# Norms in steps of a token tile and column half, products by token tile, the crowded-expert search over four experts

## The chip, the core and the metric

The kernel runs on one core of a Trainium2 chip. The metric is the time of one execution on the device, in microseconds (us).

## What is computed

Two transformer blocks over 256 tokens of width 1024, in float32. The first has two kinds of attention and a gated feed-forward network (FFN, hidden width 2816). The second has two layers, each a hybrid mixer (windowed attention, a retention in both directions, a gated merge, an output product), a layer norm, and then an FFN (layer 0) or a mixture of experts (layer 1) with another norm:

```
for layer in range(2):
    mix = hybrid_mixer(x, w_in[layer], ...)          # proj = x @ w_in, width 4864
    x = layer_norm(DEEPNORM_ALPHA * x + mix, ln1_g[layer], ln1_b[layer])
    ffn = swiglu(x, w1, w3, w2) if layer == 0 else moe_swiglu(x, router_w, router_b, w1, w3, w2)
    x = layer_norm(DEEPNORM_ALPHA * x + ffn, ln2_g[layer], ln2_b[layer])
```

The mixture has 8 experts of hidden width 1408; each token goes to the best two.

## The kernel before

Tokens are two tiles of 128 (`t` = 0, 1). Each float32 matrix product is three passes of TensorE (PE): both operands are split into a rounded part (`hi`) and the rest (`lo`). ScalarE (ACT) writes `w_hi` of a weight unit (128x2048, L520), VectorE (DVE) then `w_lo` (L890), and PE uses them. A unit is 1 MB; a ring of three places holds raw, hi and lo, so unit u+3 can be split only when PE has counted `unit_used` for unit u (`split_next`). Products go to PSUM banks 0 and 1 in turn; `evacuated` tells PE that a bank is free. Engines run their own instructions in program order, and all of them walk one handwritten list of tasks in the mixer (`ORDER2`); what an engine waits for holds up everything behind it on that engine.

A norm (`norm(n)`, L905 on DVE) takes for each tile the sum with the product before it, statistics (L903, L915, L920), waits for ACT's square root (L543), scales the rows (L926, or L928 and L929); PE transposes them (`turn_rows`, L1563), ACT and DVE take the transposes apart into `xt_hi` (L536) and `xt_lo` (L939). DVE does the statistics of both tiles, then the rows of both, then the four `xt_lo`. ACT reaches the roots only after the splits that stand before `norm` in its program; it first fetches the table of its function (ACT_TABLE_LOAD, L532). PE has the 16 transposes of `turn_rows` before any product on the new rows.

An FFN is 11 pairs: gate and up products for two tiles of hidden columns, silu and product with the hidden rows on ACT and DVE (L657 to L1137), then down products into banks 2 to 5, which zero products open (L1738) and close (L1742).

A mixer has units 0 to 26: 0 and 1 queries, 2 keys and values, 3 and 4 retention queries and keys (product with still weights, 256 columns a time), then pairs of wide units: 5 and 6 `vr`, 7 to 10 `sg` (evacuated by Silu), 11 to 18 gates, 19 to 22 the two output projections, 23 to 26 `w_out`. A wide unit (`wide_unit`) holds half the depth for 512 columns: 24 products of 512 columns, tile 0's and then tile 1's. The second unit of a pair ends the sums. `out_unit` on DVE adds them to `x` (L1304); before the last pair's sum it has the split of unit 28 (`split_next(U + 25)`) and the first statistics in its program.

The experts (L1529 to L1531 on `xg`, `h_m`) run one after the other; each has places for 128 tokens (`SLOTS`), and up to three spill passes follow for experts with more. Expert 0 on DVE also holds the search for crowded experts (`find_spills`, L1398 to L1420) and the picking of their tokens (`pick_spills`, L1425 to L1428), between `take_hidden(1)` and two splits and `gate_up(2)` (L1446). PE's `tell_spills` (L2065) is in expert 1. In this run one spill pass is made, and the second is passed over by a branch. After the passes zero products close the banks (L2084), and DVE adds them to `x` inside the last norm (L1519), then SP stores two tiles.

## Time and profile before

| | us |
|---|---|
| median of 3 runs | 1545.66 (1543.61 to 1546.42) |
| the profiled execution | 1545.3 |
| its span | 1543.4 |
| PE / DVE / ACT busy in it | 1413.3 / 1022.8 / 820.4 |
| from product end to product start at norm 2 (FFN 1 to mixer 0) | 364.3 to 379.3 |
| the same at norm 3 (mixer 0 to FFN 2) | 584.6 to 596.4 |
| experts, the spill pass with them | 1051 to 1524 |

The profiled execution took 1.9 us more than its span and is 0.4 us under the median. Rows read "start, duration, engine, line, operation, written<-read"; in brackets stands how long the engine had been idle and what ended it. The granted clock of TensorE is 1.00 at 2.4 GHz and 0.50 at 1.2 GHz; a stretch between has had both.

### The profile page before, as it was taken

Reading aid. Unit: us, or ns where it says so; the run is one execution under the profiler, and the core shown is the slowest. Engines: PE = TensorE matmul, PEld = TensorE weight load, DVE = VectorE, ACT = ScalarE, POOL = GpSimd, SP = SyncE. Lnnn points to the kernel's source line nnn. Section 1 sums busy time; section 2 is a strip of 40 time slices with the busy share of each in tenths; the row PEclk is TensorE's granted clock in tenths of the full one; section 3 lists DMA queues with packets and bytes.
Section 4 is the critical chain, followed back from the end, with each engine's and each line's share of the span. In section 5 each row is a group of like instructions: output and inputs, shape, how many; then the busy total and the mean of one; then the engine's idle time right before and its main releaser. Section 6 shows DMA issues by size and latency. Waiting matters only on the chain.

```text
span 1543.4 us, 20470 instructions
## 1 busy us (share of the span) xinstructions
PE 1413.3 (92%) x8149; PEld 1241.6 (80%) x8149; DVE 1022.8 (66%) x1018; ACT 820.4 (53%) x821; POOL 45.5 (3%) x54
## 2 busy tenths in 40 slices
PE   6976899997999987999979999859899999999994
PEld 6976899996988867999968888648788888888783
DVE  5684645556446776545564567666888888888877
ACT  6553454443654433554436544325567677767763
POOL 1000000001000000000000000000100000000000
PEclk9987999998999998999979999869999999999997
DMA  9530566565355344665653543457899999999983
GB/s 278 173 122 15 163 175 192 178 190 141 125 169 161 116 137 137 190 191 173 182 168 109 165 151 116 137 187 258 308 310 352 359 366 344 347 362 365 357 280 112
DMA packets 242921, 322.57 MB, mean 209 GB/s; under 512 B 10656, under 2 KB 145952, under 8 KB 242720
## 3 DMA queue, kind: packets, MB, share of 16 engines
q1 hardware_dynamic: 237984, 304.72, 59.9%
q0 software_dynamic: 4864, 16.84, 3.7%
q8 instruction: 50, 0.82, 0.2%
q14 instruction: 23, 0.19, 0.0%
HBM read 319.42 MB, written 2.10 MB: 208 GB/s over the span
## 4 chain that ended last, share of the span: by engine, by line
PE 82%; DVE 13%; ACT 4%; issue 2%; DMA 0%; SPq 0%; DVEq 0%; ACTq 0%
PE ps L1529 22%; PE ps L1530 21%; PE ps L1531 21%; PE ps L1729 3%; PE ps L1730 3%; PE ps L1731 3%; DVE w_lo L1389 1%; DVE w_lo L890 1%; DVE small L903 1%; PE ps L1815 1%; ACT w_hi L520 1%; PE ps L1834 1%; DVE x L928 1%; DVE x L929 1%; PE ps L1999 1%
## 5 line engine op out<-in xcount | busy, mean ns | idle before, releaser
L890 DVE TENSOR_TENSOR w_lo<-raw,w_hi 128x2048 fp32r<-128x2048 f32 x138 | 315.7, 2291 | 253.7 <-ACT w_hi L520 253.7
L520 ACT ACTIVATE w_hi<-raw 128x2048 fp32r<-128x2048 f32 x138 | 263.1, 1908 | 189.1 <-PE ps L1531 126.7
L1529 PE MATMUL ps<-xt_hi,w_hi 128*128 128x256 f32 x912 | 263.6, 289 | 3.4 <-DVE xt_lo L939 2.7
L1530 PE MATMUL ps<-xt_lo,w_hi 128*128 128x256 f32 x912 | 262.4, 288 | 0.0
L1531 PE MATMUL ps<-xt_hi,w_lo 128*128 128x256 f32 x912 | 262.0, 287 | 0.0
L1529 PEld LDWEIGHTS ps<-xt_hi,w_hi 128*128 128x128 f32 x912 | 179.5, 197 | 7.3 <-issue 5.4
L1530 PEld LDWEIGHTS ps<-xt_lo,w_hi 128*128 128x128 f32 x912 | 179.6, 197 | 0.8
L1531 PEld LDWEIGHTS ps<-xt_hi,w_lo 128*128 128x128 f32 x912 | 179.3, 197 | 0.0
L1529 PE MATMUL ps<-w_hi,xt_hi 128*128 128x512 f32 (+2 forms) x448 | 162.7, 363 | 4.6 <-DVE xt_lo L899 3.1
L1389 DVE TENSOR_TENSOR w_lo<-raw,w_hi 128x2048 fp32r<-128x2048 f32 (+1 forms) x67 | 148.1, 2217 | 28.0 <-ACT w_hi L806 27.8
L1530 PE MATMUL ps<-w_lo,xt_hi 128*128 128x512 f32 (+2 forms) x448 | 160.2, 358 | 0.0
L1531 PE MATMUL ps<-w_hi,xt_lo 128*128 128x512 f32 (+2 forms) x448 | 159.9, 357 | 0.0
L806 ACT ACTIVATE w_hi<-raw 128x2048 fp32r<-128x2048 f32 (+1 forms) x67 | 124.6, 1860 | 42.3 <-PE ps L1531 41.7
L1389 DVE TENSOR_TENSOR w_lo<-scr,w_hi 128x1536 fp32r<-128x1536 f32 (+1 forms) x55 | 108.1, 1978 | 37.0 <-ACT w_hi L806 37.0
L1529 PE MATMUL ps<-w_hi,xg_hi 128*128 128x512 f32 (+1 forms) x324 | 124.1, 383 | 1.4 <-DVE xg_lo L1394 1.4
L806 ACT ACTIVATE w_hi<-scr 128x1536 fp32r<-128x1536 f32 (+1 forms) x55 | 91.7, 1667 | 58.9 <-PE ps L1531 58.6
L1530 PE MATMUL ps<-w_lo,xg_hi 128*128 128x512 f32 (+1 forms) x324 | 122.5, 378 | 0.0
L1531 PE MATMUL ps<-w_hi,xg_lo 128*128 128x512 f32 (+1 forms) x324 | 122.4, 378 | 0.0
L1529 PEld LDWEIGHTS ps<-w_hi,xt_hi 128*128 128x128 f32 x448 | 86.6, 193 | 19.6 <-issue 4.7
L1531 PEld LDWEIGHTS ps<-w_hi,xt_lo 128*128 128x128 f32 x448 | 86.6, 193 | 12.2
L1530 PEld LDWEIGHTS ps<-w_lo,xt_hi 128*128 128x128 f32 x448 | 86.5, 193 | 11.0
L657 ACT ACTIVATE scr<-ps 128x256 f32<-128x256 f32 x44 | 16.9, 385 | 121.4 <-PE ps L1531 121.4
(379 smaller groups left out, 2562.5 us busy)
## 6 DMA issues: line engine op xcount, KB each, us to landing
raw<-in_moe_w_dram SPq DMA_DIRECT2D x150, 512.0 KB, 5.8
raw<-in_w_in_dram SPq DMA_DIRECT2D x99, 512.0 KB, 4.7
scr<-in_moe_w_dram SPq DMA_DIRECT2D x92, 512.0 KB, 6.9
raw<-in_ffn_w_dram SPq DMA_DIRECT2D x66, 512.0 KB, 4.2
scr<-in_moe_w_dram SPq DMA_DIRECT2D x54, 384.0 KB, 5.0
raw<-in_w_gate_dram SPq DMA_DIRECT2D x22, 512.0 KB, 4.1
raw<-in_w_up_dram SPq DMA_DIRECT2D x22, 512.0 KB, 5.2
raw<-in_w_down_dram SPq DMA_DIRECT2D x22, 512.0 KB, 4.3
```

The costliest lines, as they stand in the source:

```text
L520: A_(w_hi[:, slot, :], raw[:, slot, :], ACT.Copy).then_inc(hi_ready, 1)
L657: A_(silu_t[:, j, :], ps[:, (s0[1] + j) % 2, 0:T], ACT.Silu).then_inc(silu_ready, 1)
L806: A_(wh_moe[s][:, 0:width], raw_moe[k][:, 0:width], ACT.Copy).then_inc(hi_ready, 1)
L890: TTo(w_lo[:, slot, :], raw[:, slot, :], w_hi[:, slot, :].bitcast(F32), ALU.subtract).then_inc(lo_ready, 1)
L903: return nc.vector.bn_stats(stats[:, t, c, :], x[:, t, c * 512:(c + 1) * 512])
L1389: TTo(wl_moe[s][:, 0:width], raw_moe[m % RAW_MOE][:, 0:width], wh_moe[s][:, 0:width].bitcast(F32), ALU.subtract).then_inc(lo_ready, 1)
L1529: MM(dst, a_hi, b_hi, start=start, stop=False)
L1530: MM(dst, a_hi, b_lo, start=False, stop=False)
L1531: return MM(dst, a_lo, b_hi, start=False, stop=stop)
L1729: MM(dst, h_hi_t[:, j, tok], w_hi[:, s, w], start=False, stop=False)
L1730: MM(dst, h_hi_t[:, j, tok], w_lo[:, s, w], start=False, stop=False)
L1731: last = MM(dst, h_lo_t[:, j, tok], w_hi[:, s, w], start=False, stop=False)
```

## The change

- Norm: DVE works tile 0's sum, statistics and rows, then tile 1's sum and statistics, then tile 0's `xt_lo`, then tile 1's rows, then its `xt_lo`. Rows are written and told in column halves; `turn_rows` waits for each half. ACT takes tile 0's transposes apart before tile 1's root.
- FFN: the zero products are gone (start and stop flags take their place). The last pair waits for both hidden tiles, then does all down products of tile 0, tells DVE, and then those of tile 1.
- Mixer: the units are laid out anew. 0 and 1 are now the first `sg` pair, wide and done by tile (`by_rows`: tile 0 with both units, then tile 1; `unit_used` of both only in tile 1), 2 and 3 queries, 4 keys and values, 5 and 6 retention, 7 and 8 `vr`; `ORDER2` follows. Units 25 and 26 are done by tile too. `out_unit` on DVE and ACT is as before.
- Experts: `find_spills` is cut in two; expert 0 has the first part, 1 the second (`sum_spills`), 2 `pick_spills`, 3 `tell_spills` and `place_spills`.
- Sum: DVE adds the eight experts' banks to `x` ahead of the spill branch, and a spill pass's own banks after it; the closing zero products are gone. The output is stored in four pieces.

```
-ORDER2 = [("unit", 0), ("unit", 1), ("log_decay", 0), ("unit", 2), ("gqa_s", 0), ("unit", 3), ("unit", 4),
-          ("gqa_t", 0), ("unit", 5), ("decay", 3), ("unit", 6), ("gqa_s", 1), ("gqa_pv", 0), ("unit", 7), ("unit", 8),
-          ("gqa_t", 1), ("unit", 9), ("unit", 10), ("gqa_pv", 1), ("gqa_rows", 0), ("unit", 11), ("gqa_out", 0),
+ORDER2 = [("unit", 0), ("unit", 1), ("unit", 2), ("unit", 3), ("log_decay", 0), ("unit", 4), ("gqa_s", 0), ("unit", 5),
+          ("decay", 3), ("unit", 6), ("gqa_t", 0), ("unit", 7), ("gqa_s", 1), ("gqa_pv", 0), ("unit", 8), ("unit", 9),
+          ("gqa_t", 1), ("unit", 10), ("gqa_pv", 1), ("gqa_rows", 0), ("unit", 11), ("gqa_out", 0),
...
+MIX_COLS = [1792, 1792, 0, 256, 512, 768, 1024, 1280, 1280] + [2304 + (n - 9) // 2 * 512 for n in range(9, 19)]
+PAIRS = [0, 7, 9, 11, 13, 15, 17, 23, 25]
...
                     A_(rstd[:, t:t + 1], ms[:, t:t + 1], ACT.Sqrt).then_inc(rstd_ready, 1)
-                if turned:
-                    for t in range(TT):
+                    if turned:
                         for half in range(2):
...
+                        if n == 8:
                             A_(vr[:, t, :], src, ACT.Copy).then_inc(done[t], 1)
                         else:
-                            A_(sg[:, (n - 8) // 2, t, :], src, ACT.Silu).then_inc(done[t], 1)
+                            A_(sg[:, n // 10, t, :], src, ACT.Silu).then_inc(done[t], 1)
                 def unit(n):
                     src = ps[:, (Q + n) % 2, :]
                     two = src.rearrange("p (t c) -> p t c", t=2)
-                    if n in (6, 8, 10):
+                    if n in (1, 8, 10):
                         evac_wide(n)
                     else:
                         act.wait_ge(unit_used, U + n + 1)
                     done = evacuated[(Q + n) % 2]
-                    if n < 2:
-                        A_(qaT[:, 2 * n:2 * n + 2, :], two, ACT.Copy).then_inc(done, 1)
-                    elif n == 2:
+                    if n in (2, 3):
+                        A_(qaT[:, 2 * n - 4:2 * n - 2, :], two, ACT.Copy).then_inc(done, 1)
+                    elif n == 4:
                         for half in range(2):
                             for head in range(2):
                                 A_(kaT[64 * half:64 * half + 64, head, :], src[64 * head:64 * head + 64, 0:T], ACT.Copy)
                         A_(va, src[:, T:2 * T].rearrange("p (t c) -> p t c", t=2), ACT.Copy).then_inc(done, 1)
...
-                for t in range(TT):
+                def tail(t):
+                    halves = [slice(0, 512), slice(512, D)]
                     dve.wait_ge(rstd_ready, 2 * n + t + 1)
...
-                        STT(x[:, t, :], x[:, t, :], rstd[:, t:t + 1], gb[:, 1, :], ALU.mult, ALU.add).then_inc(rows_ready, 1)
-                dve.wait_ge(rows_ready, 2 * (n + 1))
+                        for c in halves:
+                            last = STT(x[:, t, c], x[:, t, c], mv[:, t, 0:1], gb[:, 0, c], ALU.subtract, ALU.mult)
+                        link(last)
+                        for c in halves:
+                            STT(x[:, t, c], x[:, t, c], rstd[:, t:t + 1], gb[:, 1, c], ALU.mult, ALU.add).then_inc(rows_ready, 1)
+                def lows(t):
+                    for half in range(2):
+                        dve.wait_ge(xt_hi_ready, 4 * n + 2 * t + half + 1)
+                        k, s = slice(4 * half, 4 * half + 4), slice(t * P, (t + 1) * P)
+                        TTo(xt_lo[:, k, s], ps[:, 2 + 2 * t + half, :].rearrange("p (k s) -> p k s", k=4),
+                            xt_hi[:, k, s].bitcast(F32), ALU.subtract).then_inc(xt_ready, 1)
+                head(0)
+                dve.wait_ge(gb_landed, 16 * (n + 1 + max(n - 1, 0)))
+                tail(0)
+                head(1)
+                if turned:
+                    lows(0)
+                tail(1)
+                if turned:
+                    lows(1)
+                dve.wait_ge(rows_ready, 4 * (n + 1))
...
                 def tile(t):
-                    dve.wait_ge(acc_done, n + 1)
+                    if t:
+                        dve.wait_ge(unit_used, U_MIX[n])
+                    else:
...
                     last = STT(spill_on[:, k, :], spill_tmp[:, a, :], k + 1.0, spill_tmp[:, 0, :], ALU.is_equal, ALU.mult)
+                link(last)
+            def sum_spills():
...
                 take_hidden(1)
-                if e == 0:
-                    find_spills()
-                    pick_spills()
+                if e < 3:
+                    (find_spills, sum_spills, pick_spills)[e]()
                 split_moe(m + 13)
...
+            def add_moe(count, alpha):
+                dve.wait_ge(ev("scattered"), count)
+                for t in range(TT):
+                    v = x[:, t, :].rearrange("p (c n) -> p c n", c=2)
+                    STT(v, v, alpha, ps[:, 4 + 2 * t:6 + 2 * t, :], ALU.mult, ALU.add).then_inc(ev("added"), 1)
+                dve.wait_ge(ev("added"), 2 * count)
             def spilled(k):
                 n = dve.value_load(spill[0:1, k:k + 1], min_val=0, max_val=T)
                 with dve.If(n > SLOTS):
                     expert(EXPERTS + k)
+                    add_moe(k + 2, 1.0)
                     if k + 1 < SPILLS:
                         spilled(k + 1)
             dve.wait_ge(ev("spill_ready"), 1)
+            add_moe(1, ALPHA)
             spilled(0)
-            def add_moe(t):
-                dve.wait_ge(ev("moe_done"), 1)
-                v = x[:, t, :].rearrange("p (c n) -> p c n", c=2)
-                link(STT(v, v, ALPHA, ps[:, 4 + 2 * t:6 + 2 * t, :], ALU.mult, ALU.add))
-            norm(6, turned=False, ready=add_moe)
+            norm(6, turned=False)
...
-                if fresh is not None:
-                    clear_acc()
                 s = (s0[0] + 2) % RING
                 pe.wait_ge(lo_ready, u + 3)
-                for j in range(2):
...
+                def down(j, t):
+                    tok = slice(t * P, (t + 1) * P)
+                    for c in range(2):
+                        w = slice(j * 1024 + c * 512, j * 1024 + (c + 1) * 512)
+                        last = product(ps[:, 2 + 2 * t + c, :], h_hi_t[:, j, tok], h_lo_t[:, j, tok], w_hi[:, s, w], w_lo[:, s, w],
+                                       fresh is not None and j == 0, closes and j == 1)
+                    return last
+                if closes:
+                    for j in range(2):
+                        pe.wait_ge(evacuated[(s0[1] + j) % 2], half_q[j] + 1)
...
-                for b in range(4):
-                    last = MM(ps[:, 2 + b, :], zeros[:, 0:P], zeros[:, :], start=False, stop=True)
-                last.then_inc(acc_done, 1)
+                        for j in range(2):
+                            last = down(j, t)
+                        if t == 0:
+                            last.then_inc(acc_done, 1)
+                    last.then_inc(unit_used, 1)
+                else:
+                    for j in range(2):
+                        pe.wait_ge(evacuated[(s0[1] + j) % 2], half_q[j] + 1)
+                        for t in range(TT):
+                            last = down(j, t)
+                    last.then_inc(unit_used, 1)
...
+                with pe.Fori(1, pairs - 1) as i:
                     ffn_pair(u0 + i * 3, (u0, q0), [i + (q0 + j) // 2 for j in range(2)])
-                close_acc()
+                ffn_pair(u0 + 3 * (pairs - 1), (u0, q0), [pairs - 1 + (q0 + j) // 2 for j in range(2)], closes=True)
...
+                def wide_part(n, part, t):
                     u, q = U + n, Q + n - part
                     pe.wait_ge(lo_ready, u + 1)
+                    if part == 0:
+                        wait_evacuated(pe, q + t - 2)
+                    return tokens_still(u % RING, t, ps[:, (q + t) % 2, :], k0=4 * part, nk=4, step=512, width=512,
+                                        start=part == 0, stop=part == 1)
+                def wide_unit(n, part):
                     for t in range(TT):
-                        if part == 0:
-                            wait_evacuated(pe, q + t - 2)
-                        last = tokens_still(u % RING, t, ps[:, (q + t) % 2, :], k0=4 * part, nk=4, step=512, width=512,
-                                            start=part == 0, stop=part == 1)
+                        last = wide_part(n, part, t)
...
+                def by_rows(n, fresh=None):
+                    for t in range(TT):
+                        for part in range(2):
+                            if fresh is not None:
+                                pe.wait_ge(xt_ready, 4 * fresh + 2 * t + part + 1)
+                            last = wide_part(n + part, part, t)
+                            if part and t == 0:
+                                last.then_inc(ev("first_rows"), 1)
+                            if t:
+                                last.then_inc(unit_used, 1)
...
-                    if n >= 5:
-                        wide_unit(n, (n - 5) % 2)
+                    if n == 0:
+                        by_rows(0, fresh=2 + 2 * l)
+                    if n < 2:
+                        return
+                    if n >= 7:
+                        wide_unit(n, 0 if n in PAIRS else 1)
                         return
...
                         pe.wait_ge(ev("merged_xt"), 4 * l + 4)
-                    wide_unit(23 + n, n % 2)
+                    if n < 2:
+                        wide_unit(23 + n, n % 2)
+                    elif n == 2:
+                        by_rows(25)
...
                 pe.wait_ge(pick_ready, e + 1)
                 for t in range(TT):
                     tok, v, dst = slice(t * P, (t + 1) * P), slice(c * 512, c * 512 + 512), ps[:, 4 + 2 * t + c, :]
-                    MM(dst, pick_now[e % 2][:, tok], y_hi[:, v], start=False, stop=False)
-                    last = MM(dst, pick_now[e % 2][:, tok], y_lo[:, v], start=False, stop=False)
+                    MM(dst, pick_now[e % 2][:, tok], y_hi[:, v], start=e >= EXPERTS, stop=False)
+                    last = MM(dst, pick_now[e % 2][:, tok], y_lo[:, v], start=False, stop=stop)
                 return last
```

## Rows read from the trace of the kernel before

**Rows 1.** The page, part 1: busy time of PE
```profile
PE 1413.3 (92%) x8149; PEld 1241.6 (80%) x8149; DVE 1022.8 (66%) x1018; ACT 820.4 (53%) x821; POOL 45.5 (3%) x54
```
**Rows 2.** Timeline, last FFN pair and norm 2: start, us, engine, line, operation
```profile
358.81 0.40 PE L1729 MATMUL ps<-w_hi,h_hi_t 128*128 128x512 f32 x1
...
360.33 0.43 DVE L1137 TENSOR_TENSOR h_lo_t<-scr,h_hi_t 128x256 fp32r<-128x256 f32 x1 [0.48 <-ACT h_hi_t L659]
...
364.28 1.07 PE L1742 MATMUL ps<-zeros 128*128 128x512 f32 x4
...
364.48 1.91 ACT L520 ACTIVATE w_hi<-raw 128x2048 fp32r<-128x2048 f32 x1 [2.37 <-PE ps L1731]
365.38 1.22 DVE L1147 SCALAR_TENSOR_TENSOR x<-x,ps 128x1024 f32<-128x1024 f32 x1 [0.95 <-PE ps L1742]
...
374.02 1.97 PE L1563 MATMUL ps<-const,x 128*128 128x128 f32 x8 [8.68 <-DVE x L929]
...
379.35 0.55 PE L1529 MATMUL ps<-xt_hi,w_hi 128*128 128x256 f32 x1 [0.65 <-DVE xt_lo L939]
```
**Rows 3.** Granted clock (after POOL) of the stretch behind a 2.1 us wait of PE
```profile
401.20:418.50 17.30, 15.20 (x113) 14.49 (x114) 7.92 (x12) 10.77 (x26) 0.00 (x0) 0.90 0.25 84
```
**Rows 4.** Timeline, last units of mixer 0 and norm 3
```profile
573.80 1.92 ACT L520 ACTIVATE w_hi<-raw 128x2048 fp32r<-128x2048 f32 x1 [3.52 <-PE ps L1531]
...
579.26 1.92 ACT L520 ACTIVATE w_hi<-raw 128x2048 fp32r<-128x2048 f32 x1 [3.55 <-PE ps L1531]
...
584.74 0.69 DVE L1304 SCALAR_TENSOR_TENSOR x<-x,ps 128x512 f32<-128x512 f32 x1
...
596.47 0.69 DVE L939 TENSOR_TENSOR xt_lo<-ps,xt_hi 128x512 fp32r<-128x512 f32 x1 [0.16 <-ACT xt_hi L536]
```
**Rows 5.** Chain that ended last, PE in mixer 0: start, us, what
```profile
431.31 2.03 PE ps L1798 x16
433.34 3.71 PE ps L1815 x32
```
**Rows 6.** Timeline of DVE and ACT, second attention group of mixer 0
```profile
433.85 2.29 DVE L890 TENSOR_TENSOR w_lo<-raw,w_hi 128x2048 fp32r<-128x2048 f32 x1 [2.48 <-ACT w_hi L520]
...
441.57 0.51 ACT L741 ACTIVATE scr<-scr,small 128x256 f32<-128x256 f32 x1 [7.83 <-DVE small L1211]
...
447.54 1.28 ACT L690 ACT_TABLE_LOAD   x1
448.84 1.09 ACT L690 ACTIVATE scr<-ps 128x512 f32<-128x512 f32 x2
```
**Rows 7.** Timeline, spill search in expert 0, and the same place in expert 1
```profile
1081.47 0.16 DVE L1398 TENSOR_SCALAR scr<-scr 128x8 f32<-128x8 f32 x1
...
1084.86 0.16 DVE L1425 COPY scr<-const 128x3 f32<-128x3 f32 x1
...
1091.84 0.77 PE L1529 MATMUL ps<-w_hi,h_hi_m 128*128 128x512 f32 x1 [5.29 <-DVE const L1446]
...
1097.34 1.49 ACT L806 ACTIVATE w_hi<-scr 128x1536 fp32r<-128x1536 f32 x1 [9.16 <-PE ps L1531]
...
1146.32 0.61 DVE L1446 SCALAR_TENSOR_TENSOR const<-ps,slot_of,scr 128x384 f32<-128x384 f32 x1
...
1147.08 0.47 PE L1529 MATMUL ps<-mt_hi,h_hi_m 128*128 128x512 f32 x1
```
**Rows 8.** Timeline of PE, first product or transpose behind three waits
```profile
172.19 3.53 PE L1563 MATMUL ps<-const,scr 128*128 128x128 f32 x16 [4.87 <-DVE scr L926]
...
544.37 0.50 PE L1529 MATMUL ps<-w_hi,mt_hi 128*128 128x512 f32 x1 [1.41 <-DVE mt_lo L899]
...
967.14 0.65 PE L1529 MATMUL ps<-w_hi,mt_hi 128*128 128x512 f32 x1 [1.41 <-DVE mt_lo L899]
```
**Rows 9.** Timeline, the end
```profile
1526.94 2.08 PE L2084 MATMUL ps<-zeros 128*128 128x512 f32 x4 [3.30 <-issue]
...
1529.06 1.22 DVE L1519 SCALAR_TENSOR_TENSOR x<-x,ps 128x1024 f32<-128x1024 f32 x1 [4.48 <-PE ps L2084]
```

More of the change, by code:

```diff
@@ L903, in part_stats, with norm, head @@
                 return nc.vector.bn_stats(stats[:, t, c, :], x[:, t, c * 512:(c + 1) * 512])
-            def norm(n, rms=False, turned=True, ready=None, begun=0, between=None, after=None):
-                for t in range(TT):
+            def norm(n, rms=False, turned=True, ready=None, begun=0, after=None):
+                def head(t):
                     if ready is not None:
@@ L932, in norm @@
-                if between is not None:
-                    between()
-                if turned:
-                    for t in range(TT):
-                        for half in range(2):
-                            dve.wait_ge(xt_hi_ready, 4 * n + 2 * t + half + 1)
-                            k, s = slice(4 * half, 4 * half + 4), slice(t * P, (t + 1) * P)
-                            TTo(xt_lo[:, k, s], ps[:, 2 + 2 * t + half, :].rearrange("p (k s) -> p k s", k=4),
-                                xt_hi[:, k, s].bitcast(F32), ALU.subtract).then_inc(xt_ready, 1)
+                        for c in halves:
+                            STT(normed[:, t, c], x[:, t, c], rstd[:, t:t + 1], gb[:, 0, c], ALU.mult, ALU.mult).then_inc(rows_ready, 1)
+                    else:
+                        for c in halves:
+                            last = STT(x[:, t, c], x[:, t, c], mv[:, t, 0:1], gb[:, 0, c], ALU.subtract, ALU.mult)
+                        link(last)
+                        for c in halves:
+                            STT(x[:, t, c], x[:, t, c], rstd[:, t:t + 1], gb[:, 1, c], ALU.mult, ALU.add).then_inc(rows_ready, 1)
@@ new lines, in lows @@
+                def lows(t):
+                    for half in range(2):
+                        dve.wait_ge(xt_hi_ready, 4 * n + 2 * t + half + 1)
[4 more added lines that the diff above has]
+                dve.wait_ge(gb_landed, 16 * (n + 1 + max(n - 1, 0)))
@@ L1732, in ffn_pair @@
-                last.then_inc(unit_used, 1)
-            def clear_acc():
-                pe.wait_ge(zeroed, 1)
-                for b in range(4):
-                    MM(ps[:, 2 + b, :], zeros[:, 0:P], zeros[:, :], start=True, stop=False)
-            def close_acc():
-                for b in range(4):
-                    last = MM(ps[:, 2 + b, :], zeros[:, 0:P], zeros[:, :], start=False, stop=True)
-                last.then_inc(acc_done, 1)
+                def down(j, t):
[5 more added lines that the diff above has]
+                    return last
@@ L1783, in unit @@
                         for c in range(2):
-                            dst = ps[:, q % 2, c * 256:(c + 1) * 256]
-                            last = weights_still(s, c * P, dst, fresh=2 + 2 * l if n == 0 else None)
+                            last = weights_still(s, c * P, ps[:, q % 2, c * 256:(c + 1) * 256])
                     last.then_inc(unit_used, 1)
                 def gqa_s(g):
-                    for q in range(3):
+                    for q in (2, 3, 4):
                         wait_evacuated(pe, Q + q)
@@ L1825, in ret_s @@
                     n = 8 * l + h
-                    for q in (3, 4):
+                    for q in (5, 6):
                         wait_evacuated(pe, Q + q)
@@ L1838, in ret_pv @@
                     n = 8 * l + h
-                    for q in (5, 6):
+                    for q in (7, 8):
                         wait_evacuated(pe, Q + q)
@@ L2082, in _ @@
             spilled(0)
-            for b in range(4):
-                last = MM(ps[:, 4 + b, :], zeros[:, 0:P], zeros[:, :], start=False, stop=True)
-            last.then_inc(ev("moe_done"), 1)
 _INS = ["x", "attn_norm_g", "w_in", "diff_q_norm_g", "diff_k_norm_g", "lambda_q1", "lambda_k1", "lambda_q2",
```

75 lines of the change are left out of this document (34 added, 41 removed).

## The prediction

> **What bounds the kernel now.** I read the page's engine table first: PE is busy 1413 us of 1543 [rows 1], and nearly all its work stays. Only its idle time, its clock and the few removed products can move the time. The chain that ended last runs through PE except at the norms, at the spill search and at the end; so the timeline there tells what each step is worth. At norm 2 the chain is: last product, zero products (end 365.35), DVE's sum (365.38), statistics (to 368.35), rows, transposes (374.02), first product (379.35) [rows 2]. At norm 3 DVE starts its last sum at 584.74, when PE is just done, and the last `xt_lo` starts at 596.47 [rows 4]. In expert 0 PE waits 5.29 us for DVE [rows 7]. Times below are made against the profiled execution, 1545.3 (span 1543.4 and 1.9 around it); the median is 0.4 above it, so nothing is corrected.
>
> Halves cost DVE nothing: two statistics over 512 columns end 1.29 us after the first starts, as long as one operation over 1024. What matters is whose turn it is on each queue. PE has all 16 transposes ahead of the first product, before and after, so tile 0's early rows do not let its products start early; tile 1's rows still set the start, and in the new order tile 0's two `xt_lo` (1.3) and a wait for the root (0.3) stand ahead of them on DVE, while the old order hid both.
>
> **Norm 1** (W_o to FFN 1). FFN products take 256 tokens at once, so they need all of `xt`, and an earlier tile 0 is worth nothing by itself. DVE: +0.3 root, +1.4 `xt_lo` of tile 0, +0.8 because these wait for ACT; half rows and the shorter row of transposes take back 1.5. Sum **+1.0**.
>
> **Opening zeros.** Four products of 0.23 for each FFN: **-1.8** in all. The closing four are in the next step.
>
> **Last FFN pair, norms 2 and 4.** Before, the last down products of hidden tile 0 start at 358.81 while DVE still makes the other half, done at 360.33+0.43=360.76 [rows 2]. Now all wait for that: PE stands 2.0 us, and ends its 24 products at 360.8+5.5=366.3 instead of 364.4. DVE could start the sum at 364.45 (0.9 earlier; its split ends there) and has its variance at 367.4. But ACT's root stands behind the split that waits for this unit: before 364.48+1.91, table 1.28 (as in rows 6), fetch 0.2, so 367.9, in time for 368.35. Now 366.3+1.9+1.3+0.2=369.7. DVE goes on at 370.0: reciprocal 0.2, two halves 1.3, first half 0.7, rows at 372.1; second half 0.6; tile 1's sum and statistics 3.0, 375.7; two `xt_lo` 1.3, 377.0; rows 0.2+1.3+0.7, 379.2. Eight transposes (1.97 in rows 2, the last 0.2 of it overlaps) give 381.0 against 379.35: +1.65. Does a 2.0 us wait also lower the clock? It is nearest to the 2.1 us wait at 401.2, behind which the stretch of 17.3 us was granted 0.90 [rows 3], that is 3.5 us at 1.2 GHz and 1.7 lost; so I add 1.8: +3.45. Twice: **+6.9** (between +3.3 and +7.5).
>
> **Mixer start.** Units 0 and 1 as 48 products of 512 columns (0.233 each) instead of 96 of 256 (0.120): -0.3. But `unit_used` of unit 0 now comes at three quarters of the pair. From there ACT has unit 3's split 1.9, Silu's table 1.3 and the first Silu 0.6 before PE may have the bank for unit 2; PE has 2.8 us of products left. PE waits 3.9-2.8=+1.1. Rows 6 show a table load (447.54, 1.28) and Silu directly at its end, 448.84. The Trainium skill (ScalarE: Activation LUTs, "What ACT_TABLE_LOAD costs") adds a drain of about 1.38 us to the 1.28 us load; by it this wait would be 1.4 longer in each mixer. The row has no such gap, and the sum goes by the row.
>
> **`vr` behind the attention's exponentials.** This is the largest step. Before, both units of `vr` and their evacuation are over before `gqa_s(1)`. Now unit 7 is before it, unit 8 after it, and unit 9 follows unit 8 at once and needs unit 7's bank. On ACT the copy of `vr` stands behind the exponentials of `gqa_s(1)`. Let the score products start at s. PE: 2.03 scores, 3.71 probabilities by values [rows 5], unit 8 in 5.6 (one unit is 579.26-573.80=5.46 from release to release [rows 4]): s+11.3. ACT splits unit 10, released at s, until s+1.95; DVE splits it and comes to its maximum 441.57-433.85=7.7 after the split's start at s+2.0 [rows 6]: s+9.7. Eight exponentials of 0.51 from 441.57: s+13.9; first copy 0.6: s+14.5. PE waits 3.1, between full units, longer than the 2.1 us case, so the clock goes too, +1.8. For each mixer -0.3+1.1+3.1+1.8=5.7; two: **+11.4** (between +6 and +14).
>
> **Units 25 and 26, norms 3 and 5.** By tile, the first rows come 2.7 us earlier, but DVE cannot take them: in its program the split of unit 28 stands ahead. That needs ACT's half, which needs unit 25's place, freed at 579.2 before, now 2.7 later (12 products). In rows 4 the chain 579.26, 1.92, 2.29, statistics 1.3, sum at 584.74 has no slack at all, so the sum starts at 587.45. Then statistics 1.85, root 0.3, rows of tile 0 with 0.2+1.3+1.3, 592.4; tile 1's 1.8; `xt_lo` 1.3; rows 0.2+1.3+0.7, 597.7; transposes, ACT and DVE bring the third `xt_lo` to 600.3 against 596.47. **+3.9** each, +7.8; norm 5 passes it on to the routing.
>
> **Spill search.** Removed: 5.3 of waiting, and the slow clock behind it: 12 products from 1091.84 to the release at 1097.34 took 5.5 for 3.1, so 2.4. Added: the same operations, 5.2 in all from 1081.47 to the end of `pick_spills` [rows 7], of which 1.5 in expert 0, 1.95 in expert 1 and 1.8, from 1084.86, in expert 2, at a place without slack: in expert 1 `gate_up(2)` ends at 1146.93 and PE starts at 1147.08. So 5.3 come back. Three waits of 1.5 to 2.0 lie between those of 1.41 (the product behind one takes 0.50 us, behind its twin in the other mixer 0.65: kept and lost [rows 8]) and 2.1 (lost); I take one loss of 2.4. Sum **0.0** (-2.4 to +4.8).
>
> **End.** PE's branch pause of 3.30 and four slow zero products of 2.08 go [rows 9], 5.4. But DVE's own branch now lies behind its sum; rows show only that it fits in 4.48 idle us. I price it as PE's, 3.3 (0 to 4.4). Roots now waited for +0.6, a last store that waits for half an operation less -0.6: **-2.1** (-5.4 to -1). The first sum ahead of the spill pass is covered: DVE is idle 6.7 us there.
>
> **Sum.** 1.0-1.8+6.9+11.4+7.8+0.0-2.1=+23.2, so **1568.5**.
>
> **The rivals.** *Waits without the clock:* PE waits as computed, but 2.0 to 3.1 us are too short to lower its clock: -3.6-3.6-2.4, 1559. For it: a 4.87 us wait at norm 1 kept the clock (16 transposes behind it in 3.53 us, 0.22 each, against 0.25 at norm 2) [rows 8]. Against: rows 3. *Clock lost everywhere,* also at norm 1 and each search step: +1.8+4.8, 1575. *Faster:* a single mechanism, at the queues of ACT and DVE: the copies and splits that I see as blocking are ready early, so tile 0's rows flow through as soon as PE frees them. It holds if the split of unit 28 has 2.7 us of slack and the root 1.5. Norms 3 and 5 then give -1.5 each, norms 2 and 4 -0.6, the `vr` and Silu waits nothing: 1.0-1.8-1.2-0.6-3.0-2.4-2.1=-10.1, 1535. Against it stands 584.74 at zero slack and the fixed order on ACT. *The split of the search is all that counts*, the new waits being mostly eaten by later slack: about 1546. Against it: PE is busy 92%, so a wait behind it finds little slack to be made up from.
>
> **How the numbers follow.** Forecast 1568.5: 0.50; without the clock, 1559: 0.20; clock everywhere, 1575: 0.14; faster, 1535: 0.11; no change, 1546: 0.05. The range leaves out the last two and a little at the top: 1552 to 1578. This kernel's measurement tells about 0.2% (3.1 us) from no change. Faster 0.12, same 0.05, slower 0.83.
>
> **What would show it.** In the trace after: PE idle about 2 us ahead of the last pair's down products in both FFNs; ACT_TABLE_LOAD for the root near 368, DVE idle ahead of tile 0's rows; PE idle 1.1 us ahead of unit 2 and 3 us ahead of unit 9, released by ACT's copy of `vr`; first `w_out` sum of the last pair 2.8 us after PE's last product; waits of 1.5 to 2 us in experts 0, 1, 2. The forecast is wrong if PE starts its products after norm 3 no later than 12 us after its last one, or unit 9 follows unit 8 without a wait.

## The result and the profile after

The changed kernel takes 1565.08 us, the median of 4 runs (1563.56 to 1568.14), against 1545.35 before (four runs, the three of the table above and one more): a ratio of 1.0133, 95% interval 1.012 to 1.0147. It is slower by 1.3%; the forecast was 1568.5. The profiled execution took 1568.1 us, with a span of 1566.3, 22.9 more than before.

The span can be laid out by stretches of PE, from its last product of one stage to its first of the next. The forecast of each is the sum of the terms of the prediction that fall into it.

| stretch | before | after | forecast | measured |
|---|---|---|---|---|
| start to last product of W_o | 167.32 | 166.41 | 0 | -0.91 |
| norm 1 | 9.20 | 10.11 | +1.0 | +0.91 |
| FFN 1 to the last gate and up product | 182.45 | 183.75 | -0.9 | +1.30 |
| last pair's down products and norm 2 | 20.38 | 24.03 | +3.45 | +3.65 |
| mixer 0 | 205.24 | 212.20 | +5.7 | +6.96 |
| norm 3 | 11.86 | 16.04 | +3.9 | +4.18 |
| FFN 2 to the last gate and up product | 184.94 | 184.14 | -0.9 | -0.80 |
| last pair's down products and norm 4 | 20.38 | 24.04 | +3.45 | +3.66 |
| mixer 1 | 208.36 | 212.54 | +5.7 | +4.18 |
| norm 5 | 12.64 | 16.81 | +3.9 | +4.17 |
| routing | 28.21 | 28.30 | 0 | +0.09 |
| experts and spill pass | 472.66 | 471.33 | 0.0 | -1.33 |
| end | 19.78 | 16.65 | -2.1 | -3.13 |
| sum | 1543.4 | 1566.3 | +23.2 | +22.9 |

PE is busy 2.7 us less than in [rows 1], so on balance all that was lost is time in which it stands. The zero products that are gone had taken about 6 us, so the work that stayed takes some 3 us more: more of it runs at the lower clock, as the sections below show.

```profile
PE 1410.6 (90%) x8129; PEld 1237.2 (79%) x8129; DVE 1027.7 (66%) x1044; ACT 822.3 (53%) x823; POOL 40.1 (3%) x54
```

The timeline of the last pair and norm 2, to be read against [rows 2]: PE waits 1.93 us for the second half of the hidden rows, ACT's last split follows PE's last product, the table load and the root follow that, and DVE, which has tile 0's variance long before, idles 3.39 us for the root. Then come the transposes of tile 0, a wait of 5.08 us, those of tile 1, and only then the first product.

```profile
362.20 0.52 PE L1556 MATMUL ps<-w_hi,h_hi_t 128*128 128x512 f32 x1 [1.93 <-DVE h_lo_t L1154]
366.81 1.22 DVE L1167 SCALAR_TENSOR_TENSOR x<-x,ps 128x1024 f32<-128x1024 f32 x1 [1.09 <-PE ps L1558]
369.56 1.91 ACT L526 ACTIVATE w_hi<-raw 128x2048 fp32r<-128x2048 f32 x1 [6.16 <-PE ps L1558]
371.48 1.28 ACT L538 ACT_TABLE_LOAD   x1
372.89 0.19 ACT L549 ACTIVATE small<-small 128x1 f32<-128x1 f32 x1
373.18 0.16 DVE L928 RECIPROCAL small<-small 128x1 f32<-128x1 f32 x1 [3.39 <-ACT small L549]
...
375.63 1.97 PE L1591 MATMUL ps<-const,x 128*128 128x128 f32 x8 [6.11 <-DVE x L937]
...
382.68 1.97 PE L1591 MATMUL ps<-const,x 128*128 128x128 f32 x8 [5.08 <-DVE x L937]
...
384.30 0.78 PE L1556 MATMUL ps<-w_hi,xt_hi 128*128 128x512 f32 x1
```

Mixer 0, the wait ahead of unit 2 and that ahead of unit 9. The second is the `vr` step: ACT has exponentials from 452.25 on, and copies `vr` (L693, 456.30) right behind them.

```profile
397.81 0.36 PE L1556 MATMUL ps<-xt_hi,w_hi 128*128 128x256 f32 x1 [1.37 <-ACT scr L695]
...
452.25 0.51 ACT L746 ACTIVATE scr<-scr,small 128x256 f32<-128x256 f32 x1 [7.75 <-DVE small L1231]
...
456.30 1.05 ACT L693 ACTIVATE scr<-ps 128x512 f32<-128x512 f32 x2
...
457.02 0.47 PE L1556 MATMUL ps<-w_hi,xt_hi 128*128 128x512 f32 x1 [3.27 <-ACT scr L693]
```

Norm 3, to be read against [rows 4]: PE's last product ends at 596.50, DVE splits unit 28 at 595.84 and comes to its sum at 599.36, 2.86 us behind PE, where it was 0.16 behind.

```profile
595.84 2.29 DVE L895 TENSOR_TENSOR w_lo<-raw,w_hi 128x2048 fp32r<-128x2048 f32 x1 [5.89 <-ACT w_hi L526]
...
599.36 0.69 DVE L1324 SCALAR_TENSOR_TENSOR x<-x,ps 128x512 f32<-128x512 f32 x1
...
604.00 1.97 PE L1591 MATMUL ps<-const,x 128*128 128x128 f32 x8 [7.51 <-DVE x L937]
...
609.92 1.97 PE L1591 MATMUL ps<-const,x 128*128 128x128 f32 x8 [3.95 <-DVE x L937]
...
612.54 0.55 PE L1556 MATMUL ps<-xt_hi,w_hi 128*128 128x256 f32 x1 [0.65 <-DVE xt_lo L943]
```

The three parts of the search, where [rows 7] have one wait of 5.29, and the end, where the branch on DVE costs 0.90 us between the sums and the statistics:

```profile
1117.52 0.47 PE L1556 MATMUL ps<-w_hi,h_hi_m 128*128 128x512 f32 x1 [1.64 <-DVE const L1470]
...
1169.86 0.47 PE L1556 MATMUL ps<-mt_hi,h_hi_m 128*128 128x512 f32 x1 [2.04 <-DVE const L1470]
...
1222.08 0.46 PE L1556 MATMUL ps<-w_hi,h_hi_m 128*128 128x512 f32 x1 [1.90 <-DVE const L1470]
...
1550.56 2.34 DVE L1534 SCALAR_TENSOR_TENSOR x<-x,ps 128x1024 f32<-128x1024 f32 x2
1553.80 1.29 DVE L908 BATCH_NORM_STATS2 small<-x 128x6 f32<-128x512 f32 x2 [0.90 <-DVE x L1534]
```

### The profile page after: what moved, and what is told of

The parts are those of the page before. It is cut to its first block, busy times and chain, and to the rows that moved or that the text cites. A ratio compares the mean times of both kernels' runs of the same rounds, so it can differ in the third digit from the quotient of the medians.

```text
span 1566.3 us, 20473 instructions
## 1 busy us (share of the span) xinstructions
PE 1410.6 (90%) x8129; PEld 1237.2 (79%) x8129; DVE 1027.7 (66%) x1044; ACT 822.3 (53%) x823; POOL 40.1 (3%) x54
## 4 chain that ended last, share of the span: by engine, by line
PE 78%; DVE 14%; ACT 5%; issue 2%; DMA 1%; SPq 0%; DVEq 0%; ACTq 0%
PE ps L1556 24%; PE ps L1557 23%; PE ps L1558 23%; DVE w_lo L1409 2%; ACT w_hi L526 1%; DVE x L934 1%; PE ps L1882 1%; DVE small L908 1%; DVE x L937 1%; DVE w_lo L895 1%; ACT w_hi L811 1%; PE ps L2050 1%; DMA raw<-in_w_in_dram 1%; PE ps L1999 1%; PE ps L1591 1%
```

## The experiments

Each is the changed kernel with the edit shown. Since the clock moves whole medians by some microseconds (below), the verdicts rest on the stretches of the trace, and the medians stand beside them.

**The changed kernel again, as the measure.** No edit.

> The changed kernel once more, unedited, as the measure for the others of this call and for how far the clock alone moves its stretches. Waits of PE at norms, mixers, pairs and the search stay as they were to 0.1 us (1.93, 6.1 and 5.08, 1.37, 3.27, 7.5 and 3.95, 1.6 to 2.0); the stretches between them move by 1.7 to 2.6 us each where the clock falls or not behind a wait. Median 1565, within 2.

Median 1568.31 (1564.53 to 1570.79), ratio 1.016 (1.0142 to 1.0179): 3.2 above the first median, where I had allowed 2. From norm 1 on PE's waits are the same to 0.04 us. Behind the first 1.93 us wait the clock held this time. The windows over the 24 down products, with the granted clock behind POOL, show what a fall costs there (7.32 against 5.73 us, 1.6). The changed kernel, then its second profile:

```profile
362.20:369.52 7.32, 7.32 (x24) 5.57 (x24) 4.94 (x5) 1.20 (x1) 0.00 (x0) 0.77 0.69 224
```
```profile
362.40:368.13 5.73, 5.72 (x24) 4.40 (x24) 4.46 (x4) 1.20 (x1) 0.00 (x0) 1.00 0.59 183
```

**Units 25 and 26 as wide units again.**

```
-                    if n < 2:
-                        wide_unit(23 + n, n % 2)
-                    elif n == 2:
-                        by_rows(25)
+                    wide_unit(23 + n, n % 2)
```

> The changed kernel with one part undone: units 25 and 26 are done as wide units again (all of 25, then all of 26). The order of the norm stays new. Theory (the freed place): by tile, unit 25's place comes free 2.7 us later, and with it ACT's and DVE's split of unit 28, behind which DVE's last sum stands. Then DVE's first last-pair sum starts 0.15 us behind PE's last product again, where it now starts 2.86 us behind, and from PE's last product to the first product of FFN 2 it is 13.3 us where it was 16.04, at norm 5 to the router 14.1 where it was 16.81; the whole 5.4 us faster than the changed kernel, some 1560. Rival (the new order of the norm is the cause): both stretches stay within 0.5 us of 16.04 and 16.81.

Norm 3 took 13.34, norm 5 14.09; median 1560.88 (1552.44 to 1568.14). PE's last product ended at 595.55, and DVE's sum started 0.16 us behind it. The freed place is the cause of these 2.7 us at each norm; the rival is out as their cause (it holds for the other 1.6, see the old order of the norm).

```profile
592.18 2.29 DVE L895 TENSOR_TENSOR w_lo<-raw,w_hi 128x2048 fp32r<-128x2048 f32 x1 [3.15 <-ACT w_hi L526]
594.39 1.28 DVE L908 BATCH_NORM_STATS2 small<-x 128x6 f32<-128x512 f32 x2
595.71 0.69 DVE L1324 SCALAR_TENSOR_TENSOR x<-x,ps 128x512 f32<-128x512 f32 x1
```

**The split of unit 28 behind the norm.** On DVE, `out_unit(2)` leaves out its `split_next`, and norms 3 and 5 end with it:

```
-                    if n < 3:
+                    if n < 2:
                         split_next(U + 23 + n)
...
                 if after is not None:
+                    if n in (3, 5):
+                        split_next(after - 1)
                     split_next(after)
```

> Units 25 and 26 by tile as in the changed kernel, but on DVE the split of unit 28 stands behind norm 3 and norm 5 and no longer ahead of the last sums. Theory: the sum of tile 0 may then start as soon as PE tells its rows, 2.75 us ahead of PE's last product, and its variance is there before PE's end; the next to be late is ACT, whose root stands behind the split of unit 29, which waits for PE's last product: root at about +2.1 us behind it where it is now at +4.74. So norm 3 takes 13.4 us in place of 16.04, norm 5 14.2; the whole 5.2 us faster. Rival: the split is not what holds the sum, nothing changes. Second rival: the gain is all of 5.6 us per norm (the sum 5.6 us earlier, nothing on ACT).

Norm 3 took 13.31, norm 5 14.07; median 1559.04 (1553.68 to 1563.79). DVE sums tile 0 at 592.00, 5.31 us ahead of PE's end at 597.31 (I had said 2.75: at this place by_rows tells tile 0 half a pair early, that is 24 products), has its variance at 593.85, and then idles 5.78 us for the root, which ACT gives only behind its split of unit 29. The next to be late is ACT, as the theory had it.

```profile
599.62 0.16 DVE L928 RECIPROCAL small<-small 128x1 f32<-128x1 f32 x1 [5.78 <-ACT small L549]
```
```profile
597.43 1.91 ACT L526 ACTIVATE w_hi<-raw 128x2048 fp32r<-128x2048 f32 x1 [0.80 <-PE ps L1560]
599.25 0.19 ACT L538 ACTIVATE small<-const 128x1 f32<-128x1 f32 x1
599.34 0.19 ACT L549 ACTIVATE small<-small 128x1 f32<-128x1 f32 x1
```

**The last FFN pair by hidden tile.**

```
                     for j in range(2):
                         pe.wait_ge(evacuated[(s0[1] + j) % 2], half_q[j] + 1)
-                    for t in range(TT):
-                        for j in range(2):
+                        for t in range(TT):
                             last = down(j, t)
-                        if t == 0:
-                            last.then_inc(acc_done, 1)
+                            if j == 1 and t == 0:
+                                last.then_inc(acc_done, 1)
```

> The last FFN pair goes by hidden tile again (both token tiles of hidden tile 0, then of hidden tile 1) and waits for each hidden tile by itself; DVE is still told of tile 0's sums ahead of tile 1's. No zero products, new norm. Theory: the 1.93 us wait goes, and with it the low clock behind it (7.32 us for 24 products, 5.5 at full clock). From the last gate and up product to the first product of the mixer it is 24.0 us now, and becomes 24.0-1.9-1.8=20.3; twice, so 7.4 us faster, 1557.7. Rival (a short wait does not set the clock): -1.9 each, 3.8 in all. Rival (ACT's root is late by its own table load and split, whatever the pair does): the gain is taken up by a longer wait for the root, 0 to 1.

From the last gate and up product to the mixer 20.24 in place of 24.03, and 20.25 at norm 4; median 1560.51 (1559.04 to 1563.75). The down products took 5.47 us without a wait. The rival of the late root is out with this order of the norm. What the edit gains depends on the clock: 3.8 us against a pair where it fell, and 2.2 against one where it held (22.43 at norm 2 of the changed kernel's second profile).

**`vr`'s first copy ahead of the exponentials.** On ACT alone (`evac_wide` gets the list of tiles):

```
-                    if n in (1, 8, 10):
-                        evac_wide(n)
+                    if n in (1, 8, 10):
+                        evac_wide(n, range(1, TT) if n == 8 else range(TT))
...
                 def gqa_s(g):
+                    if g:
+                        evac_wide(8, [0])
                     act.wait_ge(ev("g_max"), 2 * l + g + 1)
```

> On ACT alone: the copy of tile 0 of vr (unit 8) is put ahead of the exponentials of the second attention group, that of tile 1 stays behind them. PE's order is not touched. Theory: unit 9 finds its bank free when unit 8 ends; the 3.27 us wait ahead of unit 9 goes, and the low clock behind it (34.3 us at 0.95, 1.7 lost): 5.0 per mixer, 10 us faster, 1555. Tile 1's bank is needed 2.8 us later, when the exponentials (4.1 us from s+9.7) are just over. Rival (the attention itself is late, and PE would wait for it a unit later): the wait moves to the transposes behind unit 9, gain under 3 in all.

The wait ahead of unit 9 is gone in both mixers. In its place came one of 0.56 us a half unit later, for the copy of tile 1, which is not quite "just over". Mixer 0 took 210.01, mixer 1 207.00, where they had 212.20 and 212.54: -2.2 and -5.5. Median 1558.12 (1556.72 to 1559.72). In both mixers the clock fell in other work, without a wait: in mixer 0 the 320 products ahead of the 1.41 us wait took 65.83 us in place of 64.24, which took 1.6 of the gain back. Behind the 1.41 us wait it fell in mixer 0 and held in mixer 1, and that is most of the difference between the two. ACT's copy fits ahead of the maximum, which came at 451.6:

```profile
450.44 0.60 ACT L693 ACTIVATE scr<-ps 128x512 f32<-128x512 f32 x1 [6.56 <-PE ps L1560]
451.62 0.51 ACT L748 ACTIVATE scr<-scr,small 128x256 f32<-128x256 f32 x1 [0.59 <-DVE small L1233]
...
456.40 0.47 PE L1558 MATMUL ps<-w_hi,xt_hi 128*128 128x512 f32 x1 [0.56 <-ACT scr L693]
```

**The old order of the norm.**

```
                 head(0)
+                head(1)
                 dve.wait_ge(gb_landed, 16 * (n + 1 + max(n - 1, 0)))
                 tail(0)
-                head(1)
-                if turned:
-                    lows(0)
                 tail(1)
                 if turned:
+                    lows(0)
                     lows(1)
```

and ACT takes both roots before it takes the transposes apart.

> The changed kernel with the old order in every norm, on DVE and ACT: sum and statistics of both tiles, then the rows of both, then all xt_lo; rows are still told by halves, all else is as changed. Theory (the new order pays nothing, since PE has all 16 transposes ahead of the first product, and it puts tile 1's sum, statistics and tile 0's xt_lo between the two tiles' rows): tile 1's sum and statistics (3.0 us) now fit into DVE's wait for ACT's root at norms 2 and 4, so from PE's last product to the mixer's first one it is 11.1 us in place of 14.78; norms 3 and 5 take 14.8 and 15.6 in place of 16.04 and 16.81; norm 1 9.2 in place of 10.1. In all 10.7 us faster than the changed kernel, 1554.4. Rival (the new order is worth its halves, and the loss is all in the pair, the splits and the mixer): within 2 us of 1565, norm 2 no shorter than 14.5.

Norm 1 8.66, norm 2 10.70, norm 3 14.44, norm 4 10.70, norm 5 15.21: 12.8 us less in the five. The median is 1546.69 (1544.2 to 1549.64), 18.4 under the changed kernel: this is by far the dearest part of the change. The two spans differ by 23.9: 12.8 in the norms, 0.7 at the end (six versions without this edit have that too, 15.8 to 16.0 against 16.65), 0.9 in a `vr` wait that is 2.83 in place of 3.27, the rest by the clock (FFN 1 took 181.55 in place of 183.75, both pairs held the clock, 3.3; the mixers). In the wait for the root DVE now has tile 1's sum and statistics, and tile 1's transposes follow after 1.00 us:

```profile
366.38 1.21 DVE L1167 SCALAR_TENSOR_TENSOR x<-x,ps 128x1024 f32<-128x1024 f32 x1
...
369.13 0.45 ACT L549 ACTIVATE small<-small 128x1 f32<-128x1 f32 x2
369.42 0.16 DVE L929 RECIPROCAL small<-small 128x1 f32<-128x1 f32 x1
...
371.87 1.97 PE L1591 MATMUL ps<-const,x 128*128 128x128 f32 x8 [6.11 <-DVE x L938]
...
374.84 1.97 PE L1591 MATMUL ps<-const,x 128*128 128x128 f32 x8 [1.00 <-DVE x L938]
...
376.46 0.78 PE L1556 MATMUL ps<-w_hi,xt_hi 128*128 128x512 f32 x1
```

**Products of tile 0 between the transposes.** `turn_rows` gets the list of tiles, norms 2 and 4 turn only tile 0, and `by_rows` turns tile 1:

```
                     for t in range(TT):
+                        if fresh is not None and t:
+                            turn_rows(fresh, x, [1])
                         for part in range(2):
```

> On PE alone: at norms 2 and 4 the products of unit 0 and 1 on tile 0 are put between the transposes of tile 0 and those of tile 1. The norm's new order stays. Theory (the new order is worth something once PE's queue lets it through): the first product starts at about 10.3 us behind PE's last one where it is 14.78 now, and runs into the wait of 5.08 us between the two tiles' transposes; tile 1's transposes follow 5.5 us later, and unit 1 ends 24.2 us behind the last product of the FFN where it ends 26.9 us behind it now: 2.7 us for each mixer, 5.4 in all, 1559.7. Rival (the transposes of tile 1, now late, cost what the products gained, since ACT and DVE take them apart only afterwards): 0 to 1 us in all.

The first product came 10.25 us behind PE's last one, as expected. But unit 1 ended 25.12 us behind it, 1.8 less and not 2.7, and 25.63 in mixer 1, 1.3 less; median 1559.97 (1557.62 to 1561.47). The rest of the gain went into one more wait, 0.98 us ahead of tile 1's products. The first products behind the norm take 0.80 us where they stand now and took 0.78 where they stood, both at half clock.

```profile
380.97 0.80 PE L1556 MATMUL ps<-w_hi,xt_hi 128*128 128x512 f32 x1 [2.17 <-DVE xt_lo L943]
...
390.10 0.50 PE L1556 MATMUL ps<-w_hi,xt_hi 128*128 128x512 f32 x1 [0.98 <-DVE xt_lo L943]
```

**The whole search in expert 0.**

```
-                if e < 3:
-                    (find_spills, sum_spills, pick_spills)[e]()
+                if e == 0:
+                    find_spills()
+                    sum_spills()
+                    pick_spills()
```

> The changed kernel with the whole search for crowded experts in expert 0 again (the telling stays in expert 3). Theory (DVE has no slack at this place in any expert, so spreading moves the wait and does not hide it): the waits of 1.64, 2.04 and 1.90 us in experts 0, 1 and 2 become one of 5.3 to 5.6 us in expert 0; the stretch of the experts stays at 471.3, from 0.5 us less to 2.5 us more by the clock behind the waits. Rival (spreading hides a good part): the stretch grows by 3 us or more.

One wait of 5.41 us against 5.58 in three. The stretch took 475.45, 4.1 more; median 1569.63 (1561.51 to 1574.71). That is the rival's number, but not its place: from expert 0's first product to the telling in expert 3 it is 178.58 against 177.50, 1.1 more, and 3.0 were lost later, in experts that no edit touches, where the clock fell twice (0.99 over that stretch, where it had been 1.00). Of the 12 profiles with the spread search nine have 472.9 to 473.2 for the stretch and three, both of the changed kernel among them, 471.2 to 471.4; the kernel before, with the search in one piece, has 472.66. Against the nine, one piece costs 2.4 more, which the theory allows (up to 2.5). Spreading moves the wait; what it saves is no more than the clock gives or takes, and this run does not settle it further.

**Silu ahead of the split of unit 3.** On ACT, `unit(0)` evacuates tile 0 of the pair before it waits for `unit_used`, `unit(1)` tile 1:

```
+                    if n == 0:
+                        evac_wide(1, [0])
                     if n in (1, 8, 10):
-                        evac_wide(n)
+                        evac_wide(n, range(1, TT) if n == 1 else range(TT))
```

> On ACT alone: Silu of unit 0 and 1's tile 0 (with its table load) is put ahead of the split of unit 3, that of tile 1 stays behind it. Theory: bank 0 is free long before PE ends unit 1; the 1.37 us wait ahead of unit 2 goes, in both mixers, and nothing else is late (the split of unit 3 waits for unit 0's place, which comes free after Silu has ended): 2.7 us faster, 1562.4; the mixers take 210.8 and 211.2 where they took 212.20 and 212.54, give or take one fall of the clock (1.7). Rival: the split of unit 3 becomes late and PE waits for it instead, no gain.

The 1.37 us wait is gone in both mixers and none took its place. They took 208.12 and 208.14; beyond the wait 2.7 and 3.0 are the clock, which held behind the 1.41 us wait of both. Median 1560.35 (1556.29 to 1561.05).

**The edits together.** f1 has the old norm order, the pair by hidden tile, `vr` early, Silu first and the wide units; f2 keeps units 25 and 26 by tile with the late split; g1 is f2 with the pair by token tile.

> Five of the edits together on the changed kernel: the old order of the norms, the last FFN pair by hidden tile, vr's tile 0 copied ahead of the exponentials, Silu ahead of the split, units 25 and 26 wide. Of the change there stay: FFNs without zero products, rows told by halves, the new layout of the units, the spread search and the sum by parts. Theory (each of these was a wait of its own, and they add): from the 1546.7 of the old norm order, -3.8 for the pair, -5.7 for vr (its wait was 2.83 there), -2.7 for Silu, -5.0 for the wide units: 1529.5, give or take 4 for the clock; faster than the kernel before by 1%. Rival (with one wait gone the next one fills half of it): 1538.

> As f1, but units 25 and 26 stay by tile and DVE's split of unit 28 stands behind norms 3 and 5. With the old order of the norm DVE can sum tile 0 2.75 us ahead of PE's end and tile 1 at once behind it, so that the rows of tile 0 wait for ACT's root (behind its split of unit 29, +2.1 us) in place of two sums with their statistics (+3.7): 1.4 us less than f1 at each of norms 3 and 5, 1526.7. Rival: ACT's root and split cost what the early sum gains, same as f1.

> The version with the late split (f2), but its last FFN pair goes by token tile again, as in the changed kernel. With the old order of the norm the earlier word on tile 0 (2.75 us ahead of PE's end, in place of 1.37) lets DVE's first sum start earlier, which pays back most of the 1.93 us wait: from the last gate and up product to the mixer's first product 18.3 us where the clock holds behind that wait, 19.95 where it falls, against 18.20 of f2. Theory: the pair's order is worth nothing by itself, and costs the clock where it falls: 1532 to 1535. Rival (the wait of 1.93 is paid in full, as it was with the new order of the norm, 24.0 against 20.2): 1536 or more, the stretch 20 us at full clock.

f1: 1530.39 (1528.4 to 1536.96), ratio to before 0.992 (0.9901 to 0.9939), the first version that beats the kernel before. Its trace is 16.6 us shorter than the one before: 4.7 at the end, 4.4 in the two last pairs with their norms, 2.8 in the FFNs, 2.2 in the mixers, the rest in small pieces. f2: 1531.9 (1526.81 to 1536.46), 0.992 (0.99 to 0.9939), where 1526.7 was expected. At norms 3 and 5 f2 took 10.36 and 11.12 against f1's 11.72 and 12.48, the 1.4 each as expected, but the medians cannot tell them apart. g1: 1538.79 (1535.53 to 1541.17), 0.997 (0.9958 to 0.9981). Its stretch from the last gate and up product to the mixer is 18.34 where the clock held and 19.92 where it fell, against 18.20 of f2, to the point as expected; but its median is 6.9 over f2's, more than these stretches and the theory give, and in the rival's range ("1536 or more"). In the profiled executions 3.2 lie in stretches that the edit doesn't touch (FFN 1 183.14 against 181.55, mixer 1 209.30 against 207.60). Those of FFN 1 can't come from the pair: they arise in its first 24 products (4.54 against 2.95 us), ahead of the first product that the edit moves. Those of mixer 1 arise 126 us into it, without a wait. What makes up the rest of the 6.9, in executions without a profile, was not settled.

## Why the prediction was right, step by step

**Norm 1.** +0.91 for +1.0. But behind it FFN 1 took 1.30 more where 0.9 less was forecast, on the strength of the 4.87 us wait in [rows 8], of which I said that it kept the clock. That was read wrongly. The granted clock over the 16 transposes behind that wait was 0.54, so it had fallen there too; it was back at 1.00 ahead of the first product. The new order has two waits (3.48 and 2.69) with 8 transposes between them, and the low clock lasts into the products: 27 of them stand in a stretch that had 46. The kernel before, then the changed kernel, with the granted clock behind POOL:

```profile
172.19:175.72 3.53, 3.53 (x16) 3.27 (x16) 2.88 (x6) 1.79 (x3) 1.06 (x2) 0.54 0.11 36
176.52:182.00 5.48, 5.48 (x46) 5.48 (x47) 2.76 (x2) 1.14 (x1) 0.00 (x0) 1.00 0.65 185
```
```profile
176.52:182.00 5.48, 5.48 (x27) 5.48 (x28) 2.95 (x3) 1.28 (x1) 1.05 (x2) 0.54 0.52 158
```

With the old order norm 1 took 8.66 and FFN 1 came to 181.55. This term was mis-sized by 2.2; the rival "clock lost everywhere" had 1.8 for it. "Halves cost DVE nothing" was read from the statistics alone: the scaled rows take 1.41 us in two halves where one operation took 1.28, 0.13 more for each of two such steps of a tile.

**Last pair, norms 2 and 4.** The wait was 1.93 for 2.0; the sum +3.65 and +3.66 for +3.45, and the order of what is late (split, table, root) was as forecast. What failed is how I shared it out. I laid it to the pair's wait, and took the order as good but for 1.3 us of `xt_lo`. The runs show the opposite: with the pair as changed and the old order of the norm the stretch is 18.33, 2.0 less than before, because DVE then fills the wait for the root with tile 1's sum and statistics. The new order costs 4.08 at norm 2 and takes back more than the pair and the missing zeros bring. With the old order the pair's own wait costs only its clock.

**Mixer start.** Waits of 1.37 for 1.1 and 3.27 for 3.1, both with the releasers that were named, and both undone by moving one ACT operation (but for 0.56 of the second). Silu started 0.02 us behind the end of its table load (395.77 and 1.28, then 397.07), so the sum was right to go by the rows. The Trainium skill (ScalarE: Activation LUTs, "What ACT_TABLE_LOAD costs") adds a drain of about 1.38 us to the load; by it the wait would have been an estimated 2.5, and this trace does not agree. The mixers came out at +6.96 and +4.18 for +5.7 each: before, the clock behind the 1.41 us wait held in mixer 0 and fell in mixer 1 [rows 8], after it fell in both. Without that, some 2.6 us, they are alike, 4.4 and 4.2. The 1.5 that is missing to 5.7 is another fall of the clock, in unit 18 of both mixers before, which the changed kernel's two profiles don't have.

**Units 25 and 26.** DVE's sum 2.86 us behind PE's last product, 2.8 forecast; norms +4.18 and +4.17 for +3.9. Undoing the units alone gave back 2.7 of each, the old order 1.6.

**Search.** 1.64, 2.04 and 1.90 for 1.5, 1.95 and 1.8, and one fall of the clock for one. The stretch came out at -1.33 for 0.0; most profiles with the same three waits have 473.0, +0.3.

**End.** -3.13 for -2.1: the mis-sized term is DVE's branch, priced as PE's 3.3 and measured at 0.90. Against it stand 0.86 us between PE's last product and the sum, in which DVE still has a split (1548.36 to 1550.56), and some 0.5 in the norm itself.

**The clock.** I had it fall behind each wait of 1.93 and 3.27. Over all profiles it fell behind the first in 11 of 20 cases and behind the second in 12 of 16. The profiled execution of the changed kernel had all four fall and is the slowest of its four runs; that is why the forecast, which is of such a run, lies 3.4 over the median.

**The total.** That it came within 0.4 us of the profiled execution is in part luck. The waits and what ends them were right, but the terms beside them were off and cancel: FFN 1 by +2.2 and mixer 0 by +1.3, against mixer 1 by -1.5, the experts by -1.3, the end by -1.0 and the start by -0.9.

**The rivals.** "Waits without the clock" (1559) describes nearly every other of the 1.93 us waits and a quarter of those of 3.27. "Faster" failed at its condition, slack at the split of unit 28 and at the root: DVE's sum moved by 2.7 of the 2.7. A time of that size was in reach, though not by the change as it stands: with the old order of the norm and with ACT's and DVE's queues put right (f1, f2) it is 1530 to 1532.

## What to carry to other kernels

When work is told in smaller pieces, list for each engine what stands ahead of the reaction to the piece in its program: here a split on DVE, a split and a table load on ACT, exponentials ahead of one copy, 16 transposes on PE. Those on DVE and ACT cost 2.7, 1.4 and 3.3 us each time; letting products in between the transposes brought 1.3 to 1.8. Five re-orderings together were worth 35 us. And an order is to be judged by what fills the waits that remain: finishing tile 0 first left DVE idle for ACT's root, while the old order had the other tile's sum for it.

## What the runs showed of the chip that was not expected

The fall of the clock came out differently at some places from one execution to the next, and not at others. Over the 14 profiles, behind the 1.41 us wait of the mixers it fell in 16 of 28 cases; behind the 1.64 us wait in expert 0 in none of 12; behind the 2.02 us wait in expert 1 in 10 of 12, and behind the 1.90 us wait in expert 2 in exactly the 2 where it had held in expert 1. A longer wait was no surer sign than a shorter one. The two profiles of the changed kernel alone differ so, with the same waits: behind the 3.27 us wait and behind the 1.41 us wait of mixer 0 it fell in one and held in the other. Each fall costs 1.6 us, with what follows it up to 3. Four runs of one and the same kernel (units wide again) lie 15.7 us apart, 1552.44 to 1568.14; the mean granted clock of these two was 0.949 and 0.939, which is about 16 us more lost over the span, as much as they differ. It also fell without a wait of 0.3 us or more: before, unit 18 took 7.02 us for 24 products that otherwise take 5.72, in both mixers. The products just ahead of it, of 32 rows (L1834), already ran at a clock of 0.74. Why the old order of the norms brought 5 to 8 us more than its waits explain (18.4 and 21.6 against the two medians of the changed kernel, 13.7 by the norms and the `vr` wait) is told by this only in part: the profiles show where the clock held, not why it did there.
